# Row groups, blocks and one ones-product in the small products of an eight-core decoder step

## The chip, the cores and the metric

The kernel runs on the eight cores of one Trainium2 chip. All cores run the same program on their own data. The time is that of the slowest core on the device, in microseconds, as the median of several runs. The profile is one execution of the program, read on its slowest core, core 5.

## What is computed

One inference step of a decoder layer with four parallel gated branches and an MLP, for a prompt of 1024 tokens and for 8 sample sequences of 8 tokens that share the weights. All is float32. Cut to what matters here:

```python
proj = rms_norm(x) @ w_in          # (qa, fa, ia, ga, qb, kb, vb, ob, igb, fgb, bc, cc, xc, ad, gd, gates)
# branch a, HGRN2: S_t = diag(f_t) S_{t-1} + k_t v_t^T,  o_t = S_t^T q_t,  k_t = 1 - f_t
scores = einsum('blhd,bmhd,blmhd->bhlm', q, k, exp(cum_l - cum_m))     # causal
# branch b, mLSTM, stabilised by a running maximum m_t
qk  = einsum('blhd,bmhd->blmh', q, k) * w                               # w = exp(d - m_t), causal
num = qk @ v + w_inter * (q @ c)
den = qk.sum(axis=2) + w_inter * (q @ n)
h   = num / maximum(abs(den), exp(-m_t))
c_new, n_new = decay * c + (w_state * k)^T v,  decay * n + sum(w_state * k)
# branches c and d: short gated convolution, Conformer convolution with layer norm
merged = sum over branches of sigmoid(gates) * (o_branch @ w_branch)
x = x + merged @ w_out;  x = x + relu(rms_norm(x) @ w_up)**2 @ w_down;  y = rms_norm(x)
```

## The kernel before

Each core owns 128 prompt tokens and one sample sequence of 8 tokens, T = 136 columns in all, with features on the partitions. It also computes what the 896 tokens ahead of its own (its history) leave in the states. The weights come as units of 128x2048 elements (1 MB) through a ring of buffers, four at first and nine from the unit `qa` on. Each engine runs one program in the order of the list ITEMS; semaphores tie the engines together. An item `unit` is one projection of 256 output columns: 16 products of 128x128 weights with 136 columns (L526). Four PSUM banks take the results in turn; banks 4 to 7 are for the small products, called side items, which run one at a time: TensorE waits for `side_free` of the one before, and the engine that empties the banks waits for `side_done`.

The stages in time: projections of the own tokens and of the convolutions; the history part (`fa_hist`, then `tile` for ia, kb and vb), whose products are split in a high and a low part, three products each (L532 to L534), the low parts of the weights made by VectorE (`w_lo`, semaphore `w_lo_done`, asked for at every k at L632 and L643); then, from about 263 to 384 us, the sixteen gate units and the last eight projections, one side item behind each; then the branches, `w_out`, `w_up` and `w_down`.

The side items that are touched:

- `rows_cols` (L620): fourteen transposes of 4 rows by 128 columns, from `hc` and `h_rstd` in turn, into banks 6 and 7. `h_rstd` holds the same row in every partition.
- `a_level` i, i from 0 to 7 (L684): for each of 4 heads one 128x128 product of `kA` and `qA`. A level is of use only where the key lies in the lower and the query in the upper half of a block of 2^i tokens; VectorE takes those places over with a mask (`copy_predicated` into `scT`, L1349). Levels 0 to 3 have one more product for the sample (L690).
- `b_decay`, `b_inter`, `b_floor` (L735): a row of one value per head and token is to be spread over all 128 partitions. VectorE writes it into `aden` as a diagonal over 4 partitions (`spread_row`), and two products with ones of 4 rows and 272 columns each do the rest, one for banks 6 and 7 each.
- `b_turn_k` and `b_state_s` (L751): keys of the sample, 32 rows, times values spread over the heads (`vbS_h`), two products of 258 columns.
- `b_out` (L757): the denominator as ones times `qn` (272 columns) plus ones times `wT` (256 columns), two of each, and the numerator.

Before `b_out` come, in order, `b_cols`, `b_decay`, level 0, `b_turn_k`, level 1, `b_turn_v`, level 2, `b_score`, level 3, `b_inter`, level 4, `b_floor`, level 5, `b_state`, level 6, `b_state_s`, level 7. `qn` is made by VectorE at `b_inter`, `wT` is finished at `b_score`.

Of the kernel before, what the change touches and what calls it, by code (L numbers as in the profile page):

```python
# [19 lines left out]
ALU = mybir.AluOpType  # L20
# [4 lines left out]
P = 128  # L25
# [3 lines left out]
OWN = SEQ // NCORES  # L29
LS = 8  # L30
T = OWN + LS
HS = 4 * LS
# [11 lines left out]
H = 4  # L44
# [165 lines left out]
SIDE = {it: n for n, it in enumerate([it for it in ITEMS if it[0] in SIDE_KINDS])}  # L210
UNIT_AT = {x: n for n, x in enumerate(UNITS)}
RING = 4
TAIL = UNIT_AT["qa", 0]


# [25 lines left out]
def build(nc, a, o):  # L241
    with ExitStack() as top:
        def sb(stack, name, shape, dt=F32):
            return stack.enter_context(nc.sbuf_tensor(name, shape, dt))
# [3 lines left out]
        def sem(name):  # L248
            if name not in sems:
                sems[name] = top.enter_context(nc.semaphore(name))  # L250
            return sems[name]
# [5 lines left out]
        ones = sb(top, "ones", [P, P])  # L257
# [10 lines left out]
        c_st = sb(top, "c_st", [P, H, P + 2])  # L268
# [8 lines left out]
        ps = top.enter_context(nc.psum_tensor("ps", [P, 8, 512], F32))  # L277
# [48 lines left out]
        with ExitStack() as st:  # L326
            w_more = sb(st, "w_more", [P, EXTRA, UNIT])
            gS = sb(st, "gS", [P, 4 * KT, T])
            merged = sb(st, "merged", [P, KT, T])
            s_end, ss_end = [sb(st, n, [P, H, P]) for n in ("s_end", "ss_end")]  # L330
            c_end, cs_end = [sb(st, n, [P, H, P + 2]) for n in ("c_end", "cs_end")]
            rstd1 = sb(st, "rstd1", [P, T])
            rstd2 = sb(st, "rstd2", [P, T])
            with ExitStack() as mlp:
                mtmp = sb(mlp, "mtmp", [P, 2, 2, T])
                x1 = sb(mlp, "x1", [P, KT, T])
                sq1 = sb(mlp, "sq1", [P, KT, T])
                sqsum = sb(mlp, "sqsum", [P, T])
                hm = sb(mlp, "hm", [P, KT, T])
                u_t = sb(mlp, "u_t", [P, FF // P, T])  # L340
                ur = sb(mlp, "ur", [P, 2, 2, T])
            kA, qA, gaS, scT, oA, sqA, o_a, rA = [sb(st, n, [P, H, T]) for n in
                                              ("kA", "qA", "gaS", "scT", "oA", "sqA", "o_a", "rA")]
            kA_s, vA_s, kB_s, vB_s = [sb(st, n, [P, HS]) for n in ("kA_s", "vA_s", "kB_s", "vB_s")]
            scS = sb(st, "scS", [HS, HS])
            tree = sb(st, "tree", [P, H * T])
            vO, kO, s_in = [sb(st, n, [P, H, P]) for n in ("vO", "kO", "s_in")]
            vS, kS = [sb(st, n, [HS, P]) for n in ("vS", "kS")]
            vS_h = sb(st, "vS_h", [HS, H, P])
            qB, obS, flo, hB, sqB, o_b, rB, qs, aden = [  # L350
                sb(st, n, [P, H, T]) for n in ("qB", "obS", "flo", "hB", "sqB", "o_b", "rB", "qs", "aden")]
            wT, kwO = [sb(st, n, [P, H, P]) for n in ("wT", "kwO")]
            qn = sb(st, "qn", [P, H, T])
            wS = sb(st, "wS", [HS, HS])
            kwS = sb(st, "kwS", [HS, P])
            vbS_h = sb(st, "vbS_h", [HS, H, P + 2])
            rows_s = sb(st, "rows_s", [H, 2, H, LS])
            vbO, c_in = [sb(st, n, [P, H, P + 2]) for n in ("vbO", "c_in")]
            vbS = sb(st, "vbS", [HS, P + 2])
            cols = sb(st, "cols", [P, 2, H])  # L360
            cols_s = sb(st, "cols_s", [HS, 2])
            cdec = sb(st, "cdec", [P, H, 2])
            sgt = sb(st, "sgt", [P, 2, 2, T])
            eps = sb(st, "eps", [P, 1])
# [8 lines left out]
        def pair(b, n=T):  # L373
            return ps[:, b, 0:2 * n].rearrange("p (x n) -> p x n", x=2)

        def heads(b, n=P, m=P):
            return ps[0:m, b, 0:H * n].rearrange("p (h n) -> p h n", h=H)

        def smp(n=HS):
            return ps[0:HS, 7, 0:n]  # L380
# [119 lines left out]
        def _(pe):  # L500
# [79 lines left out]
            for it in ITEMS:  # L580
# [39 lines left out]
                elif kind == "rows_cols":  # L620
                    pe.wait_ge(sem("rows_act"), 2)
                    pe.wait_ge(sem("con_in"), 16)
                    for t in range(NH):
                        pe.transpose(ps[:, 6, t * H:(t + 1) * H], hc[0:H, t * P:(t + 1) * P], ident[0:H, 0:H])
                        mm = pe.transpose(ps[:, 7, t * H:(t + 1) * H], h_rstd[0:H, t * P:(t + 1) * P], ident[0:H, 0:H])
                    side_done(it, mm)
                elif kind == "fa_hist":
                    _, b, half = it
                    wait_bank(it)
                    wait_hist_lo(pe, half)  # L630
                    for k in range(KT):
                        pe.wait_ge(sem("w_lo_done"), 2 * (k // 2) + 2)  # L632
                        c = slice(half * HF, (half + 1) * HF)
                        w = slice(b * P, (b + 1) * P)
                        mm = product(bank(JOB[it])[:, 0:HF], w_hi[:, k, w], w_lo[:, k, w], xh_hi[:, k, c],
                                     xh_lo[:, k, c], k == 0, k == KT - 1)
                    done(it, mm)
                elif kind == "tile":
# [1 line left out]
                    g = ("fa", "ia", "kb", "vb").index(name)  # L640
                    wait_bank(it)
                    for k in range(KT):
                        pe.wait_ge(sem("w_lo_done"), 8 * g + 2 * (k // 2) + 2)  # L643
                        c = slice(t * P, (t + 1) * P)
                        mm = product(bank(JOB[it]), xh_hi[:, k, c], xh_lo[:, k, c], w_hi[:, k, :], w_lo[:, k, :],
                                     k == 0, k == KT - 1)
# [37 lines left out]
                elif kind == "a_level":  # L684
                    pe.wait_ge(sem("a_level"), it[1] + 1)
                    for h in range(H):
                        mm = pe.matmul(heads(6)[:, h, :], kA[:, h, 0:OWN], qA[:, h, 0:OWN], start=True, stop=True)  # L687

                    if 1 << it[1] <= LS:
                        mm = pe.matmul(smp(), kA_s[:, :], qA[:, :, OWN:T], start=True, stop=True)  # L690
# [44 lines left out]
                elif kind in ("b_inter", "b_floor", "b_decay"):  # L735
                    pe.wait_ge(sem("row_spread"), ("b_decay", "b_inter", "b_floor").index(kind) + 1)
                    for j in range(2):
                        mm = pe.matmul(pair(6 + j), ones[0:H, :], aden[0:H, 2 * j:2 * j + 2, :], start=True, stop=True)
                    side_done(it, mm)
                elif kind == "b_score":  # L740
                    wait_evac(pe, ("unit", UNIT_AT["qb", 1]))
# [9 lines left out]
                elif kind == "b_state_s":  # L751
                    pe.wait_ge(sem("v_spread"), 1)
                    for j in range(2):
                        mm = pe.matmul(pair(6 + j, P + 1), kwS[:, :], vbS_h[:, 2 * j:2 * j + 2, 0:P + 1], start=True,
                                       stop=True)
                    side_done(it, mm)
                elif kind == "b_out":  # L757
                    pe.wait_ge(sem("qn"), 1)

                    for j in range(2):  # L760
                        t = slice(2 * j, 2 * j + 2)
                        pe.matmul(pair(4 + j), ones[:, :], qn[:, t, :], start=True, stop=False)
                        pe.matmul(pair(4 + j)[:, :, 0:OWN], ones[:, :], wT[:, t, :], start=False, stop=False)
                    for h in range(H):
                        out = pair(6 + h // 2)[:, h % 2, :]
                        pe.matmul(out[:, 0:OWN], vbO[:, h, 0:P], wT[:, h, :], start=True, stop=False)
# [334 lines left out]
        def _(dve):  # L1101
            links = [0]

            def link(ins):

                links[0] += 1
                ins.then_inc(sem("dve_link"), 1)
                dve.wait_ge(sem("dve_link"), links[0])

            def tt(out, x, y, op):  # L1110
                return dve.tensor_tensor(out, x, y, op)  # L1111
# [4 lines left out]
            def ts(out, x, s0, s1, op0, op1):  # L1116
                return dve.tensor_scalar(out, x, s0, s1, op0, op1)
# [4 lines left out]
            def free_side(ins):  # L1122
                ins.then_inc(sem("side_free"), 1)

            def spread(v, shape):
                return v.broadcast_to(shape)
# [208 lines left out]
            def level(it):  # L1335
# [10 lines left out]
                if i == 1:  # L1346
                    dve.wait_ge(sem("levels_in"), 16)
                mask = lvm[:, i - 1, :].rearrange("p (o n) -> p o n", o=1)
                ins = dve.copy_predicated(scT[:, :, 0:P], spread(mask, [P, H, P]), heads(6))  # L1349
                if 2 * s <= LS:  # L1350
                    ins = dve.copy_predicated(scS[:, :], lvm[0:HS, i - 1, 0:HS], smp())
                free_side(ins)
# [21 lines left out]

            def spread_row(row):

                shape = [H, H, T]
                tt(aden[0:H, :, :], spread(row[:, :].rearrange("p (o n) -> p o n", o=1), shape),
                   spread(ident[0:H, 0:H].rearrange("p (h o) -> p h o", o=1), shape), ALU.mult) \
                    .then_inc(sem("row_spread"), 1)  # L1380

            def pack_few(few, v):
                return dve.tensor_copy(few[:, :].rearrange("p (h n) -> p h n", h=H), v[:, :, OWN:T])
# [1 line left out]
            def spread_values(v, out, n):  # L1385

                dve.wait_ge(sem("v_turned"), n)
                shape = [HS, H, v.shape[1]]
                tt(out, spread(v.rearrange("p (o n) -> p o n", o=1), shape), spread(head_of, shape), ALU.mult) \
                    .then_inc(sem("v_spread"), 1)  # L1390
# [17 lines left out]
            for it in ITEMS:  # L1408
# [144 lines left out]
                    dve.tensor_copy(cols[:, :, :], ps[:, 6, 0:2 * H].rearrange("p (j h) -> p j h", h=H))  # L1553
                    free_side(dve.tensor_copy(cols_s[:, :], smp(2)))
                elif kind == "b_inter":
                    spread_values(vbS[:, 0:P + 1], vbS_h[:, :, 0:P + 1], 1)
                    wait_side(dve, it)
                    spread_row(floor_row)
                    wait_evac(dve, ("unit", UNIT_AT["qb", 0]))
# [6 lines left out]

                    dve.wait_ge(sem("side_free"), SIDE[it] + 1)
                    dve.wait_ge(sem("states_in"), 32)
                    tt(qn[:, :, 0:OWN], qs[:, :, 0:OWN], spread(c_st[:, :, P:P + 1], [P, H, OWN]), ALU.mult)
                    tt(qn[:, :, OWN:T], qs[:, :, OWN:T], spread(c_in[:, :, P:P + 1], [P, H, LS]), ALU.mult) \  # L1570
                        .then_inc(sem("qn"), 1)
                elif kind == "b_decay":
# [17 lines left out]
                elif kind == "b_turn_k":  # L1590
                    wait_side(dve, it)
                    tt(kwO[:, :, :], heads(6), spread(cols[:, 1, :].rearrange("p (h o) -> p h o", o=1), [P, H, P]),
                       ALU.mult)
                    free_side(ts(kwS[:, :], smp(P), cols_s[:, 1:2], None, ALU.mult, ALU.bypass))
                elif kind in ("b_state", "b_state_s"):
                    wait_side(dve, it)
                    j, old, new = (0, c_st, c_end) if kind == "b_state" else (1, c_in, cs_end)
# [176 lines left out]
```

## Time and profile before

| | |
|---|---|
| median of the runs | 555.21 us (lowest 554.67) |
| the profiled execution | 555.83 us, its span 554.0 us on core 5 (552.1 to 554.0 over the cores) |
| TensorE busy | 540.0 us, 97% |
| weight loads of TensorE | 503.6 us, 91%, beside the matmuls |
| VectorE, ScalarE, GpSimdE busy | 229.8 (41%), 126.4 (23%), 20.0 us (4%) |
| granted clock of TensorE | 0.995 of full speed |
| DMA | 99.1 MB, 179 GB/s over the span |

In the profile PE is TensorE's matmuls, PEld its weight loads, DVE VectorE, ACT ScalarE, SP the queue that issues DMAs. A float32 product shows as two records. Lengths of matmul records overlap, since they are pipelined; the pace of TensorE is read from the starts. L numbers are lines of the kernel before.

### The profile page before, as it was taken

The numbers are of one execution on the slowest core, as the hardware profiler recorded it, in microseconds if no ns is written. First come the engines' busy times: TensorE is split into PE (matmuls) and PEld (weight loads), VectorE is DVE, ScalarE is ACT, GpSimd is POOL, SyncE is SP. The second block draws the span as 40 slices with busy tenths as digits, with TensorE's granted clock in tenths as the row PEclk, the third lists the DMA queues.
The fourth block names the chain that finished last, engine by engine and source line by source line (L and its number), as shares of the span: only waits on it lengthen the run. The fifth ranks groups of instructions, "written<-read, shape, count | busy, mean of one in ns | idle before, by whom it ended". The sixth has DMA issues, their size and how long they took to land.

```text
span 554.0 us, 9056 instructions; the slowest of 8 cores (552.1 to 554.0 us)
## 1 busy us (share of the span) xinstructions
PE 540.0 (97%) x3890; PEld 503.6 (91%) x3890; DVE 229.8 (41%) x518; ACT 126.4 (23%) x227; POOL 20.0 (4%) x27
## 2 busy tenths in 40 slices
PE   4999999999999999999999999999999999999995
PEld 4999789988888889888999999999999999999995
DVE  2335956998887627000332412454643310000024
ACT  2237867740031114010211010132001100000001
POOL 0033420000000000000000000000000000000000
PEclk9999999999999999999999999999999999999999
DMA  8999600350002100400799866464799888888911
GB/s 210 332 316 328 237 1 0 106 199 1 1 1 103 50 0 1 153 0 1 240 336 342 334 208 227 151 247 160 247 292 332 270 283 293 283 284 274 253 17 41
DMA packets 19815, 99.10 MB, mean 179 GB/s; under 512 B 1940, under 2 KB 7452, under 8 KB 8896
## 3 DMA queue, kind: packets, MB, share of 16 engines
q1 hardware_dynamic: 19776, 98.53, 53.9%
q8 instruction: 31, 0.51, 0.4%
q14 instruction: 8, 0.07, 0.0%
HBM read 96.22 MB, written 2.30 MB: 178 GB/s over the span
## 4 chain that ended last, share of the span: by engine, by line
PE 84%; DVE 7%; ACT 5%; issue 2%; DMA 2%; SPq 0%; DVEq 0%; ACTq 0%
PE ps L526 38%; PE ps L809 8%; PE ps L532 7%; PE ps L534 7%; PE ps L533 7%; PE ps L787 5%; PE ps L822 3%; DVE w_lo L1111 2%; DMA w_raw<-in_wts 2%; PE ps L687 1%; PE ps L674 1%; PE ps L662 1%; DVE h_rstd L1424 1%; ACT L983 1%; ACT dec L986 1%
## 5 line engine op out<-in xcount | busy, mean ns | idle before, releaser
L526 PE MATMUL ps<-ho,w_raw 128*128 128x136 f32 (+2 forms) x896 | 110.1, 281 | 0.0
L526 PEld LDWEIGHTS ps<-ho,w_raw 128*128 128x128 f32 x896 | 107.2, 189 | 2.6 <-issue 2.2
L532 PE MATMUL ps<-w_hi,xh_hi 128*128 128x512 f32 x168 | 67.0, 399 | 0.0
L534 PE MATMUL ps<-w_hi,xh_lo 128*128 128x512 f32 x168 | 65.5, 390 | 0.0
L533 PE MATMUL ps<-w_lo,xh_hi 128*128 128x512 f32 x168 | 65.4, 389 | 0.0
L526 PE MATMUL ps<-ho,w_more 128*128 128x136 f32 x384 | 47.1, 280 | 0.0
L526 PEld LDWEIGHTS ps<-ho,w_more 128*128 128x128 f32 x384 | 45.3, 189 | 1.3 <-issue 1.1
L1111 DVE TENSOR_TENSOR u_t<-ps,ur 128x272 f32<-128x272 f32 x16 | 7.1, 442 | 88.0 <-ACT ur L900 88.0
L534 PEld LDWEIGHTS ps<-w_hi,xh_lo 128*128 128x128 f32 x168 | 31.5, 188 | 6.7
L533 PEld LDWEIGHTS ps<-w_lo,xh_hi 128*128 128x128 f32 x168 | 31.6, 188 | 6.1
L532 PEld LDWEIGHTS ps<-w_hi,xh_hi 128*128 128x128 f32 x168 | 31.6, 188 | 6.0
L1114 DVE SCALAR_TENSOR_TENSOR y_d<-e_d,par,y_d 128x166 f32<-128x166 f32 x120 | 36.9, 384 | 0.0
L526 PE MATMUL ps<-sq,w_more 128*128 128x136 f32 x256 | 31.0, 279 | 0.0
L526 PEld LDWEIGHTS ps<-sq,w_more 128*128 128x128 f32 x256 | 30.2, 190 | 0.0
L900 ACT ACTIVATE ur<-ps 128x272 f32<-128x272 f32 x16 | 6.4, 397 | 93.1 <-PE ps L526 93.1
L809 PE MATMUL ps<-u_t,w_more 128*128 128x136 f32 x224 | 27.1, 279 | 0.0
L809 PEld LDWEIGHTS ps<-u_t,w_more 128*128 128x128 f32 x224 | 26.5, 190 | 0.0
L532 PE MATMUL ps<-xh_hi,w_hi 128*128 128x448 f32 x64 | 23.7, 370 | 0.0
L533 PE MATMUL ps<-xh_lo,w_hi 128*128 128x448 f32 x64 | 23.4, 365 | 0.0
L534 PE MATMUL ps<-xh_hi,w_lo 128*128 128x448 f32 x64 | 23.4, 365 | 0.0
L1114 DVE SCALAR_TENSOR_TENSOR xh_lo<-xh_raw,par,xh_hi 128x448 fp32r<-128x448 f32 x16 | 17.5, 1146 | 9.7 <-PE ps L601 9.7
L1111 DVE TENSOR_TENSOR w_lo<-w_raw,w_hi 128x512 fp32r<-128x512 f32 x32 | 19.6, 686 | 0.6 <-ACT w_hi L837 0.5
(334 smaller groups left out, 706.1 us busy)
## 6 DMA issues: line engine op xcount, KB each, us to landing
w_raw<-in_wts SPq DMA_DIRECT2D x49, 1024.0 KB, 6.7
w_more<-in_wts SPq DMA_DIRECT2D x36, 1024.0 KB, 6.2
xh_raw<-in_x_hist SPq DMA_DIRECT2D x4, 896.0 KB, 12.4
w_raw<-in_wts SPq DMA_DIRECT2D x4, 256.0 KB, 7.0
xo<-in_x_own SPq DMA_DIRECT2D x2, 334.0 KB, 4.8
x<-in_x_own SPq DMA_DIRECT2D x1, 544.0 KB, 9.2
out_y<-x SPq DMA_DIRECT2D x2, 204.0 KB
out_conf<-e_d SPq DMA_DIRECT2D x1, 392.0 KB
```

What stands on the lines that cost most here:

```text
L526: mm = pe.matmul(bank(JOB[it])[:, x * n:(x + 1) * n], w[:, k, x * P:(x + 1) * P], src[:, k, 0:n], start=k == 0, stop=k == nk - 1)
L532: pe.matmul(out, lh, rh, start=first, stop=False)
L533: pe.matmul(out, lh, rl, start=False, stop=False)
L534: return pe.matmul(out, ll, rh, start=False, stop=last)
L662: mm = pe.matmul(ps[:, 4, c], kd[:, t % 2, c], vt[:, t % 2, c], start=t == 0 and h == 0, stop=t == NH - 1, skip_group_check=True)
L674: mm = pe.matmul(ps[:, 4 + h // 2, h % 2 * (P + 1):(h % 2 + 1) * (P + 1)], kw[:, t, h * P:(h + 1) * P], va[:, t % 2, h, 0:P + 1], start=t ...
L787: mm = pe.matmul(bank(JOB[it])[:, x * T:(x + 1) * T], w[:, k, c:c + P], src[:, k, :], start=k == 0, stop=k == FT - 1)
L809: mm = pe.matmul(total(n), w[:, k, n * P:(n + 1) * P], u_t[:, 2 * i + k, :], start=i == 0 and k == 0 and n < 3, stop=False, skip_group_che ...
L822: mm = pe.matmul(total(n), w[:, k, n % 2 * P:(n % 2 + 1) * P], u_t[:, 24 + k, :], start=False, stop=k == KT - 1, skip_group_check=True)
L900: act.activation(ur[:, p % 2, :, :], src, ACT.Relu).then_inc(sem("relu"), 1)
L1111: return dve.tensor_tensor(out, x, y, op)
L1114: return dve.scalar_tensor_tensor(out, x, sc, y, op0, op1)
```

## The change

Five edits of the program; its tables and the order of the items stay.

```diff
+LEVEL_PARTS = {6: ((slice(0, 32), slice(32, 64)), (slice(64, 96), slice(96, 128))), 7: ((slice(0, 64), slice(64, 128)),)}
...
+            kwS = sb(st, "kwS", [2 * HS, P])
+            vbS_h = sb(st, "vbS_h", [2 * HS, H // 2, P + 2])
...
 TensorE, rows_cols
-                        mm = pe.transpose(ps[:, 7, t * H:(t + 1) * H], h_rstd[0:H, t * P:(t + 1) * P], ident[0:H, 0:H])
+                        mm = pe.transpose(ps[:, 7, t * H:(t + 1) * H], h_rstd[HS:HS + H, t * P:(t + 1) * P],
+                                          ident[HS:HS + H, HS:HS + H])
 TensorE, fa_hist and tile
-                        pe.wait_ge(sem("w_lo_done"), 2 * (k // 2) + 2)
+                        if (b, half) == (0, 0) and k % 2 == 0:
+                            pe.wait_ge(sem("w_lo_done"), k + 2)
...
-                        pe.wait_ge(sem("w_lo_done"), 8 * g + 2 * (k // 2) + 2)
+                        if t == 0 and k % 2 == 0:
+                            pe.wait_ge(sem("w_lo_done"), 8 * g + k + 2)
 TensorE, a_level
-                        mm = pe.matmul(heads(6)[:, h, :], kA[:, h, 0:OWN], qA[:, h, 0:OWN], start=True, stop=True)
+                        for k, q in LEVEL_PARTS.get(it[1], ((slice(0, OWN), slice(0, OWN)),)):
+                            mm = pe.matmul(heads(6)[k, h, q], kA[:, h, k], qA[:, h, q], start=True, stop=True)
 TensorE, b_inter, b_floor, b_decay
-                        mm = pe.matmul(pair(6 + j), ones[0:H, :], aden[0:H, 2 * j:2 * j + 2, :], start=True, stop=True)
+                        r = slice(32 * j, 32 * j + H)
+                        mm = pe.matmul(pair(6 + j), ones[r, :], aden[r, 2 * j:2 * j + 2, :], start=True, stop=True)
 TensorE, b_state_s
-                        mm = pe.matmul(pair(6 + j, P + 1), kwS[:, :], vbS_h[:, 2 * j:2 * j + 2, 0:P + 1], start=True,
-                                       stop=True)
+                        r = slice(j * HS, (j + 1) * HS)
+                        mm = pe.matmul(pair(6 + j, P + 1), kwS[r, :], vbS_h[r, :, 0:P + 1], start=True, stop=True)
 TensorE, b_out
                         pe.matmul(pair(4 + j), ones[:, :], qn[:, t, :], start=True, stop=False)
-                        pe.matmul(pair(4 + j)[:, :, 0:OWN], ones[:, :], wT[:, t, :], start=False, stop=False)
 VectorE, a_level
-                ins = dve.copy_predicated(scT[:, :, 0:P], spread(mask, [P, H, P]), heads(6))
+                if i in LEVEL_PARTS:
+                    for k, q in LEVEL_PARTS[i]:
+                        ins = dve.tensor_copy(scT[k, :, q], heads(6)[k, :, q])
+                else:
+                    ins = dve.copy_predicated(scT[:, :, 0:P], spread(mask, [P, H, P]), heads(6))
 VectorE, spread_row
-                shape = [H, H, T]
-                tt(aden[0:H, :, :], ...)
+                shape = [H, 2, T]
+                for j in range(2):
+                    h = slice(2 * j, 2 * j + 2)
+                    ins = tt(aden[32 * j:32 * j + H, h, :], spread(row[:, :].rearrange("p (o n) -> p o n", o=1), shape),
+                             spread(ident[0:H, h].rearrange("p (h o) -> p h o", o=1), shape), ALU.mult)
+                ins.then_inc(sem("row_spread"), 1)
 VectorE, b_inter (vbS_h is spread in two halves, to partitions 0 to 31 and 32 to 63, likewise) and
-                    tt(qn[:, :, 0:OWN], qs[:, :, 0:OWN], spread(c_st[:, :, P:P + 1], [P, H, OWN]), ALU.mult)
+                    link(tt(qn[:, :, 0:OWN], qs[:, :, 0:OWN], spread(c_st[:, :, P:P + 1], [P, H, OWN]), ALU.mult))
+                    tt(qn[:, :, 0:OWN], qn[:, :, 0:OWN], wT[:, :, :], ALU.add)
 VectorE, b_turn_k
-                    free_side(ts(kwS[:, :], smp(P), cols_s[:, 1:2], None, ALU.mult, ALU.bypass))
+                    ts(kwS[0:HS, :], smp(P), cols_s[:, 1:2], None, ALU.mult, ALU.bypass)
+                    free_side(ts(kwS[HS:2 * HS, :], smp(P), cols_s[:, 1:2], None, ALU.mult, ALU.bypass))
```

On TensorE, from `b_state_s` through level 7 into `b_out`, this stands before (each row is a run of equal products, output, inputs and columns):

```order
L754 MATMUL ps<-vbS_h,kwS 128x258 x2
L526 MATMUL ps<-ho,w_more 128x136 x16
L687 MATMUL ps<-qA,kA 128x128 x4
L526 MATMUL ps<-ho,w_more 128x136 x16
L762 MATMUL ps<-qn,ones 128x272
L763 MATMUL ps<-wT,ones 128x2x128
L762 MATMUL ps<-qn,ones 128x272
L763 MATMUL ps<-wT,ones 128x2x128
L766 MATMUL ps<-wT,vbO 128x128
```

And at the same place of the change, whose lines are numbered anew:

```order
L763 MATMUL ps<-vbS_h,kwS 128x258 x2
L529 MATMUL ps<-ho,w_more 128x136 x16
L694 MATMUL ps<-qA,kA 64x64 x4
L529 MATMUL ps<-ho,w_more 128x136 x16
L770 MATMUL ps<-qn,ones 128x272 x2
L773 MATMUL ps<-wT,vbO 128x128
```

The two products with `wT` are gone, level 7 is four products of 64x64, and level 6, two units earlier, is eight of 32x32. The number of products in `b_state_s` and in the three spreads stays; only the partitions that they read differ.

On VectorE at `b_inter` this stands before:

```order
L1111 TENSOR_TENSOR vbS_h<-vbS,con 32x4x129
L1111 TENSOR_TENSOR aden<-floor_row,con 4x544
L1563 COPY cdec<-ps 128x4
L1111 TENSOR_TENSOR qs<-ps,qB 128x272
L1563 COPY cdec<-ps 128x4
L1111 TENSOR_TENSOR qs<-ps,qB 128x272
L1111 TENSOR_TENSOR qn<-qs,c_st 128x4x128
L1111 TENSOR_TENSOR qn<-qs,c_in 128x4x8
L1349 COPY_PREDICATED scT<-lvm,ps 128x4x128
```

And in the change:

```order
L1118 TENSOR_TENSOR vbS_h<-vbS,con 32x2x129 x2
L1118 TENSOR_TENSOR aden<-floor_row,con 4x272 x2
L1582 COPY cdec<-ps 128x4
L1118 TENSOR_TENSOR qs<-ps,qB 128x272
L1582 COPY cdec<-ps 128x4
L1118 TENSOR_TENSOR qs<-ps,qB 128x272
L1118 TENSOR_TENSOR qn<-qs,c_st 128x4x128
L1118 TENSOR_TENSOR qn<-qn,wT 128x4x128
L1118 TENSOR_TENSOR qn<-qs,c_in 128x4x8
L1360 COPY_PREDICATED scT<-lvm,ps 128x4x128
```

Each spread is two instructions of half the length, and `qn` takes one more addition.

## Rows read from the trace of the kernel before

**Rows 1.** Windows: us, busy us (and instructions) of each engine, TensorE clock, DMA share.

```profile
core 5: us, PE busy (x) PEld busy (x) DVE busy (x) ACT busy (x) POOL busy (x), PEclk, DMA share, GB/s
16.50:122.20 105.70, 105.34 (x704) 94.36 (x703) 71.70 (x107) 64.76 (x106) 19.10 (x19) 1.00 0.56 185
122.20:263.00 140.80, 140.78 (x753) 121.10 (x754) 68.22 (x185) 24.78 (x42) 0.00 (x0) 1.00 0.09 35
263.00:532.00 269.00, 268.89 (x2267) 263.88 (x2266) 76.67 (x185) 30.99 (x66) 0.19 (x3) 1.00 0.79 261
```

**Rows 2.** Chain that ended last, in time: start us, length us, what.

```profile
51.46 0.38 ACT fA L877
...
110.20 0.62 ACT w_hi L837
...
121.02 1.10 DVE dec L1111
```

**Rows 3.** Timeline of TensorE near 117 and 122 us: start, length, instruction.

```profile
116.69 0.39 PE L534 MATMUL ps<-w_hi,xh_lo 128*128 128x512 f32 x1
116.92 0.39 PE L532 MATMUL ps<-w_hi,xh_hi 128*128 128x512 f32 x1
117.15 0.39 PE L533 MATMUL ps<-w_lo,xh_hi 128*128 128x512 f32 x1
...
122.22 0.66 PE L654 MATMUL ps<-con,dec 128*128 128x128 f32 x4 [0.38 <-DVEq L1467]
```

**Rows 4.** The same timeline from 315 to 340 us.

```profile
315.22 3.87 PE L526 MATMUL ps<-ho,w_raw 128*128 128x136 f32 x32
319.02 1.18 PE L738 MATMUL ps<-aden,ones 4*128 4x272 f32 x4
320.13 3.97 PE L526 MATMUL ps<-ho,w_raw 128*128 128x136 f32 x32
323.94 1.05 PE L687 MATMUL ps<-qA,kA 128*128 128x128 f32 x8
324.83 3.87 PE L526 MATMUL ps<-ho,w_more 128*128 128x136 f32 x32
328.55 1.05 PE L748 MATMUL ps<-vbO,kwO 128*128 128x129 f32 x8
...
337.84 1.13 PE L754 MATMUL ps<-vbS_h,kwS 32*128 32x258 f32 x4
338.90 3.97 PE L526 MATMUL ps<-ho,w_more 128*128 128x136 f32 x32
```

**Rows 5.** Chain of waits, first of two equal pieces in b_out.

```profile
347.93 0.43 PE ps L763 x2
```

**Rows 6.** Timeline of TensorE around L690, 275 to 278 us.

```profile
275.94 1.05 PE L687 MATMUL ps<-qA,kA 128*128 128x128 f32 x8
276.92 0.25 PE L690 MATMUL ps<-qA,kA_s 128*32 128x32 f32 x2
277.10 3.97 PE L526 MATMUL ps<-ho,w_raw 128*128 128x136 f32 x32
```

**Rows 7.** Timeline of TensorE at L607; then rows_cols in the groups by form.

```profile
46.87 0.65 PE L607 MATMUL ps<-ho,wif 128*32 128x136 f32 x16
47.44 3.98 PE L526 MATMUL ps<-ho,w_raw 128*128 128x136 f32 x32
...
L624 PE MATMUL ps<-con,hc 4*128 4x4 f32 x7 | 1.0, 201 | 0.0
```

**Rows 8.** Timeline of VectorE: last piece of b_decay, qn, the next level.

```profile
274.38 0.35 DVE L1114 SCALAR_TENSOR_TENSOR wS<-ps,cols_s,con 32x16 f32<-32x16 f32 x2
...
312.21 0.69 DVE L1111 TENSOR_TENSOR qn<-qs,c_st 128x512 f32<-128x512 f32 x1
...
315.42 0.74 DVE L1349 COPY_PREDICATED scT<-lvm,ps 128x512 f32<-128x512 uint8 x1 [2.42 <-PE ps L687]
```

**Rows 9.** DMA issues: times issued, size, median us to landing.

```profile
w_raw<-in_wts SPq DMA_DIRECT2D x49, 1024.0 KB, 6.7
```

More of the change, by code:

```diff
@@ L354, in build @@
             wS = sb(st, "wS", [HS, HS])
-            kwS = sb(st, "kwS", [HS, P])
-            vbS_h = sb(st, "vbS_h", [HS, H, P + 2])
+            kwS = sb(st, "kwS", [2 * HS, P])
+            vbS_h = sb(st, "vbS_h", [2 * HS, H // 2, P + 2])
             rows_s = sb(st, "rows_s", [H, 2, H, LS])
@@ L1375, in spread_row @@
             def spread_row(row):
-                shape = [H, H, T]
-                tt(aden[0:H, :, :], spread(row[:, :].rearrange("p (o n) -> p o n", o=1), shape),
-                   spread(ident[0:H, 0:H].rearrange("p (h o) -> p h o", o=1), shape), ALU.mult) \
-                    .then_inc(sem("row_spread"), 1)
+                shape = [H, 2, T]
[4 more added lines that the diff above has]
+                ins.then_inc(sem("row_spread"), 1)
             def pack_few(few, v):
@@ L1555, in _ @@
                 elif kind == "b_inter":
-                    spread_values(vbS[:, 0:P + 1], vbS_h[:, :, 0:P + 1], 1)
+                    dve.wait_ge(sem("v_turned"), 1)
+                    for j in range(2):
+                        shape = [HS, 2, P + 1]
+                        ins = tt(vbS_h[j * HS:(j + 1) * HS, :, 0:P + 1],
+                                 spread(vbS[:, 0:P + 1].rearrange("p (o n) -> p o n", o=1), shape),
+                                 spread(head_of[:, 2 * j:2 * j + 2, :], shape), ALU.mult)
+                    ins.then_inc(sem("v_spread"), 1)
                     wait_side(dve, it)
```

## The prediction

> **What bounds the kernel now.** I read the busy time by stage first [rows 1]. From 16.5 us to 532 us TensorE is busy for 515.0 of 515.5 us at the full granted clock, while VectorE and ScalarE work for 217 and 121 us of it, added up over the three stretches. So nearly everywhere an instruction taken off TensorE is worth its own length, and nothing else is worth anything. The exception is found in the chain of waits [rows 2]: from 51.46 to 122.22 us it names ScalarE and VectorE, not TensorE, and the timeline shows TensorE waiting 0.38 us at 122.22 for the last decay of VectorE (L1467) before its transposes L654 [rows 3]. TensorE was busy before that too, so two chains arrive there 0.38 us apart. Whatever TensorE saves ahead of 122.22 only lengthens this wait. What it saves behind 122.22 moves all that follows. Third I read TensorE's own pace, item by item, between 263 and 384 us, where the small products stand between projection units.
>
> **The prices.** A float32 product appears as two records. The records of 256 columns take 0.43 us for two, so 0.215 each or 0.84 ns a column [rows 5]; those of 128 columns take 0.111 (323.94 to 324.83, eight records) [rows 4]. A whole unit of 32 records takes 3.72 us between products of its own shape (324.83 to 328.55) [rows 4]. Beside a product of few rows it is longer: the unit ahead of L738 takes 3.80, the unit behind it 3.81, and L738 itself 1.11, where four records of 272 columns at 0.84 ns make 0.91 [rows 4]. So one change into the shape 4 by 128 and back costs 0.08 + 0.20 + 0.09 = 0.37 us on top of the columns. Narrow outputs pay alike [rows 6]: the eight records of L687 take 0.98 instead of 0.89 ahead of L690, the two records of L690 (32 columns, 0.028 each) take 0.18 instead of 0.06, and the unit behind them I take as 0.09 longer again: 0.30 us.
>
> **The change, part by part.**
>
> *One ones-product.* b_out drops two products of wT, 0.43 us each [rows 5]: **-0.86 us**, certain, on the path. The sum goes to VectorE as one more tt of 128x512 behind b_inter. Its sister qn took 0.69 us, started at 312.21, and VectorE was next needed at 315.42 [rows 8]; the qn product is not run before 347 us. With 0.8 us more (the tt and a link) VectorE ends near 313.8. It costs nothing; without this cover it would cost 0.8.
>
> *Row groups for b_decay, b_inter and b_floor.* The second product of each pair reads rows 32 to 35 and so stands in another part of the array than the first. No product of before does this with rows. The nearest row does it with columns: L607 runs sixteen records of 136 columns on four column groups in 0.57 us (46.87 to 47.44) [rows 7], where one after another they would take 1.86 (0.116 each, from the 3.72 unit). That is nearly four at once. If two row groups overlap likewise, each of the three products needs two steps of 0.228 instead of four and saves 0.457: **-1.37 us**. The shape changes stay. Bounds: nothing saved, and 1.37.
>
> *Row groups for b_state_s.* The same with 258 columns: 1.06 us now (337.84 to 338.90) [rows 4], that is 4 x 0.217 + 0.20; two steps fewer save **-0.43 us**; bounds 0 and 0.43. The second kwS and the two half spreads on VectorE are of 0.1 to 0.2 us each. The tightest place is b_decay: VectorE frees the side banks at 274.73 (274.38 + 0.35) [rows 8] and L687 starts at 275.94 [rows 6]. TensorE will come 0.46 earlier and VectorE up to 0.2 later, which leaves 0.5 us.
>
> *Wide levels by blocks.* Levels 6 and 7 each take 0.89 us now, with no change of shape around them. Afterwards they pay the 0.30 of a narrow shape. Level 7: eight records of 64 columns at half of 0.111 make 0.44, in all 0.74, a gain of 0.15; if such a record costs as much as a whole one, 0.89 + 0.30, a loss of 0.30. I take **-0.10**, near the gain, since L607's narrow records go at 0.036 on the mean [rows 7]. Level 6: sixteen records of 32 columns on two column groups. Two at once: 0.22 + 0.30, a gain of 0.37. One after another: 0.45 + 0.30, a gain of 0.14. At 0.036 each: 0.87, a gain of 0.02. I take **-0.20**. VectorE's copies become smaller than the predicated ones and lie in its idle time.
>
> The Trainium skill speaks against a larger gain here: "TensorE: Matmul & The Clock Gate", section "Wait — 56ns, not 53.3ns?", has a floor of about 25 ns from start to start, however few the columns. By it level 6 would be an estimated 16 x 0.025 + 0.30 = 0.70 us, a gain of 0.19; by overlap at the pace of the columns it would be 0.37, and the total 2.95 or 3.13.
>
> *Row groups in rows_cols.* Fourteen small transposes in about 1.0 us [rows 7] may go up to twice as fast. They run ahead of 122.22, so the gain, at most 0.5, goes into the wait of 0.38: **0**.
>
> *Waits for low parts.* The step from L534 to the waiting L532 takes 0.23 us, and that from L532 to L533 without a wait takes 0.23 as well (116.69, 116.92, 117.15) [rows 3]. The wait is looked at while the matmul ahead still streams, so its removal is worth **0**. The first tile, where the parts are made, keeps its waits.
>
> *Sum:* 0.86 + 1.37 + 0.43 + 0.20 + 0.10 = 2.96 us. Its bounds are 0.86 + 0 + 0 + 0.02 - 0.30 = 0.58 and 0.86 + 1.37 + 0.43 + 0.37 + 0.15 = 3.18. The profiled execution took 555.83 us, so it would take 552.9; that execution lies 0.6 above the median 555.21, and against the median the forecast is **552.3 us**. Nothing later takes the gain back: weights are asked for when a unit's slot is freed, so they move along, and land 6 to 7 us after [rows 9], while a slot is used again nine units of 3.7 us later.
>
> **The rivals.**
>
> *Passes in order.* The two records of a product may have to start in order, so that only the last of the first product and the first of the second overlap: three steps instead of two. Each pair then saves one step, 3 x 0.228 + 0.217 = 0.90 instead of 1.80, and the total is 2.06: 553.2 us. Against it: L607's sixteen records would not fit into 0.57 us in such an order. The Trainium skill ("TensorE: Matmul & The Clock Gate", section "Part 3: Packing small matmuls") gives 3.07 times for four row groups, not four times. An estimate by that, 1.30 times the ideal, would save 1.26 on the four pairs, between this case and mine, 552.8 us.
>
> *No overlap by rows.* Both products use all 128 columns, so they could share an output path; L607 shows disjoint columns only. Then 0.86 + 0.14 + 0.10 = 1.10: 554.1 us.
>
> *Each change of row or column group costs like a change of shape* (slower). A drain and an exposed load inside a product are 0.20 [rows 4]; at 0.19 a change the four pairs pay 0.76, level 6 with seven changes 1.33 less its 0.14, rows_cols with thirteen changes 2.47 less the 0.38 of slack, and 0.96 is gained: 0.76 + 1.19 + 2.09 - 0.96 = 3.1 slower, 558.3 us. It decides from about 0.06 us a change (24 of them against 1.10 + 0.38). L607 changes its column group at every record and pays nothing like it.
>
> *The change does less than it says:* a later engine takes the place, for example VectorE behind b_decay once the 0.5 us of slack is used up; then some of the 2.96 is lost at one place, about 555 us at the worst.
>
> **How the numbers follow.** Overlap by rows as forecast 0.66, passes in order 0.12, no overlap 0.10, drains 0.06, lost later 0.06. The likeliest gives 552.3. The sum's bounds give 552.0 to 554.6; the executions shown (lowest 554.67, profiled 555.83) spread over 1.2 us, of which I put 1.0 on each side: 551.0 to 555.6. That takes in all cases but the drains and what may lie outside all of them. A measurement of this kernel can tell about 2%, 11 us, from no change, and every case lies inside that: within 2% 0.97, faster 0.01, slower 0.02.
>
> **What would show it.** Right: in the profile afterwards a b_floor, b_inter and b_decay of about 0.65 us from start to the next unit and a b_state_s of 0.63, their records starting in pairs; level 6 near 0.6 to 0.7 with longer units on both sides; b_out shorter by 0.86; tile steps of 0.23 as before; a wait at L654 grown from 0.38 by what rows_cols saved. Wrong: pairs of 1.11 as before, or longer; a wait of TensorE for VectorE between 263 and 384 us that was not there; or a stretch from 122 us to the end that is not shorter by 2 to 3 us.

## The result, and the profile after

The changed kernel takes 552.21 us (median of 4 runs, 551.91 to 552.85), the kernel before beside it 555.21 us (554.67 to 556.02). The ratio is 0.9946, 95% interval [0.9929, 0.9964]: a gain of 3.0 us or 0.5%. That lies inside the 2% that count as no change, but the interval lies below 1. The forecast was 552.3 us. The profiled execution took 552.02 us, its span is 550.2 us on core 7.

The total mixes the gain with what happens ahead of the first product with `ho`, where TensorE waits for its first weights: on the eight cores of the changed kernel that product starts at 18.63 to 19.84 us. So the gain is read from stretches of the trace. From the first transpose of `dec` to the first product of `o_c` the kernel before takes 261.26 us (122.22 to 383.48 on core 5), the changed one 258.17 (121.16 to 379.33 on core 7); over the eight cores it is 261.16 to 261.29 and 258.11 to 258.23. From `o_c` to the last product of `w_down` it is 163.56 us in both. So all of the gain, 3.1 us, arises behind `dec` and before `o_c`, nothing later gives it back, and the 2.96 of the sum stands against 3.05 to 3.1. Within it, `dec` to `b_cols` is 144.47 and 144.43 us, and `b_cols` to `o_c`, where all the items with a gain lie, 116.79 and 113.74. One execution of the kernel before (652.94 us), all those of eight of the eleven kernels below and a few of the other three had a lower granted clock on some cores (in the eight on cores 4 to 7, about 0.87), so these totals are not used, and in the eight this stretch is read on core 0 or 1, which agree in it to 0.02 us.

The timeline of TensorE on core 7 of the changed kernel (start, length, instruction) has at the places of [rows 3 and 4]:

```profile
106.69 0.22 PE L627 MATMUL ps<-con,hc 4*128 4x4 f32 x1
106.69 0.22 PE L628 MATMUL ps<-con,h_rstd 4*128 4x4 f32 x1
...
107.22 7.68 PE L529 MATMUL ps<-ho,w_raw 128*128 128x136 f32 x64
...
117.05 0.39 PE L536 MATMUL ps<-w_lo,xh_hi 128*128 128x512 f32 x1
117.28 0.39 PE L537 MATMUL ps<-w_hi,xh_lo 128*128 128x512 f32 x1
117.50 0.39 PE L535 MATMUL ps<-w_hi,xh_hi 128*128 128x512 f32 x1
...
121.16 0.66 PE L660 MATMUL ps<-con,dec 128*128 128x128 f32 x4 [0.78 <-DVEq L1480]
...
317.02 0.73 PE L746 MATMUL ps<-aden,ones 4*128 4x272 f32 x4
317.68 3.97 PE L529 MATMUL ps<-ho,w_raw 128*128 128x136 f32 x32
...
326.98 3.87 PE L529 MATMUL ps<-ho,w_more 128*128 128x136 f32 x32
330.78 0.45 PE L694 MATMUL ps<-qA,kA 128*32 128x32 f32 x16
331.16 3.97 PE L529 MATMUL ps<-ho,w_more 128*128 128x136 f32 x32
335.06 0.70 PE L763 MATMUL ps<-vbS_h,kwS 32*128 32x258 f32 x4
335.70 3.98 PE L529 MATMUL ps<-ho,w_more 128*128 128x136 f32 x32
339.60 0.68 PE L694 MATMUL ps<-qA,kA 128*64 128x64 f32 x8
340.21 3.98 PE L529 MATMUL ps<-ho,w_more 128*128 128x136 f32 x32
344.02 1.08 PE L770 MATMUL ps<-qn,ones 128*128 128x272 f32 x4
344.94 0.27 PE L773 MATMUL ps<-wT,vbO 128*128 128x128 f32 x1
```

Read from start to next start: `b_floor` takes 0.66 us where it took 1.11, `b_state_s` 0.64 where it took 1.06, level 6 0.38 and level 7 0.61 where a level took 0.89 [rows 4], and the denominators 0.92 us, without the two pieces of 0.43 [rows 5]. The step into the tile's first product, which waited before, is 0.22 as the one ahead of it is 0.23. In `rows_cols` the two transposes of a pair now start together. In the kernel before they came one after another (timeline of TensorE, core 5):

```profile
107.75 0.22 PE L624 MATMUL ps<-con,hc 4*128 4x4 f32 x1
107.83 0.20 PE L625 MATMUL ps<-con,h_rstd 4*128 4x4 f32 x1
...
108.70 7.68 PE L526 MATMUL ps<-ho,w_raw 128*128 128x136 f32 x64
```

So `rows_cols` went from 0.95 to 0.53 us, and the wait at the `dec` transposes grew from 0.38 [rows 3] to 0.78: nearly all of its gain is there as idle time. From the first product with `ho` to that transpose it is 101.39 us before (20.83 to 122.22, core 5) and 101.38 after (19.78 to 121.16, core 7). The stretch behind shows the same full TensorE as [rows 1] (window, us, PE and PEld busy, then the other engines):

```profile
263.00:532.00 269.00, 268.89 (x2296) 263.94 (x2296) 78.08 (x192) 31.18 (x67) 0.00 (x0) 1.00 0.82 261
```

VectorE's extra addition at `b_inter` found its cover, as its timeline shows (against [rows 8]):

```profile
311.23 0.69 DVE L1118 TENSOR_TENSOR qn<-qn,wT 128x512 f32<-128x512 f32 x1
313.42 0.73 DVE L1360 COPY_PREDICATED scT<-lvm,ps 128x512 f32<-128x512 uint8 x1 [1.40 <-PE ps L694]
```

It is idle for 1.40 us before the next level where it was for 2.42.

### The profile page after: what moved, and what is told of

Same layout as the page of the kernel before. It is cut to its first block, busy times and chain, and to the rows that moved or that the text cites. A ratio compares the mean times of both kernels' runs of the same rounds, so it can differ in the third digit from the quotient of the medians.

```text
span 550.2 us, 9053 instructions; the slowest of 8 cores (548.8 to 550.2 us)
## 1 busy us (share of the span) xinstructions
PE 535.4 (97%) x3894; PEld 499.5 (91%) x3894; DVE 231.4 (42%) x525; ACT 126.3 (23%) x227; POOL 20.0 (4%) x27
## 4 chain that ended last, share of the span: by engine, by line
PE 85%; DVE 7%; ACT 5%; issue 2%; DMA 1%; DVEq 0%; SPq 0%; ACTq 0%
PE ps L529 39%; PE ps L816 8%; PE ps L535 7%; PE ps L537 7%; PE ps L536 7%; PE ps L794 5%; PE ps L829 3%; DVE w_lo L1118 2%; PE ps L549 1%; PE ps L680 1%; PE ps L668 1%; DMA w_raw<-in_wts 1%; PE ps L694 1%; DVE h_rstd L1437 1%; ACT L990 1%
```

## The experiments

The kernels are read in the stretch from `b_cols` to `o_c`. This table has the start of its first and of its last product in the timeline of TensorE:

| kernel | core | `b_cols` | `o_c` | us between |
|---|---|---|---|---|
| before | 5 | 266.69 | 383.48 | 116.79 |
| changed | 7 | 265.59 | 379.33 | 113.74 |
| x1_rows | 0 | 266.61 | 381.62 | 115.01 |
| x2_ones | 0 | 265.39 | 381.33 | 115.94 |
| x3_levels | 1 | 264.08 | 380.47 | 116.39 |
| x4_waits_cols | 0 | 267.23 | 384.02 | 116.79 |
| x5_three_waits | 0 | 265.21 | 382.00 | 116.79 |
| x9_work_ahead | 0 | 265.21 | 378.95 | 113.74 |
| x10_work_behind | 0 | 267.31 | 381.72 | 114.41 |
| x7_blocks | 0 | 266.75 | 377.97 | 111.22 |
| x6_four_groups | 0 | 264.13 | 377.25 | 113.12 |
| x8_both | 6 | 267.24 | 377.84 | 110.60 |
| x11_spread_behind | 1 | 267.14 | 377.52 | 110.38 |

**Each part alone, on the kernel before.** First the row groups of the three spreads and of `b_state_s`:

```diff
-pe.matmul(pair(6 + j), ones[0:H, :], aden[0:H, 2 * j:2 * j + 2, :], start=True, stop=True)
+r = slice(32 * j, 32 * j + H)
+pe.matmul(pair(6 + j), ones[r, :], aden[r, 2 * j:2 * j + 2, :], start=True, stop=True)
 (kwS and vbS_h in b_state_s likewise)
```

> The kernel before with the row groups of b_decay, b_inter, b_floor and b_state_s alone. Measured by the stretch from the first transpose of dec to the first product of o_c, 261.26 us before and 258.17 after the whole change. Theory (two row groups run side by side): each of the three spreads takes about 0.66 us to the next unit instead of 1.11, b_state_s 0.64 instead of 1.06, the stretch is 1.8 us shorter, 259.5. Rival (the passes start in order): 0.9 shorter, 260.4. Rival (what shortened those places was the shorter levels and b_out beside them): 1.11 and 1.06 stay, 261.3.

Timeline of TensorE, core 0:

```profile
318.04 0.73 PE L739 MATMUL ps<-aden,ones 4*128 4x272 f32 x4
318.69 3.98 PE L526 MATMUL ps<-ho,w_raw 128*128 128x136 f32 x32
...
336.40 0.70 PE L756 MATMUL ps<-vbS_h,kwS 32*128 32x258 f32 x4
337.03 3.98 PE L526 MATMUL ps<-ho,w_more 128*128 128x136 f32 x32
```

0.65 and 0.63 us; the stretch is 1.78 shorter, where 1.80 was priced. The overlap can be seen in the single records: in `b_floor` the first records of the two products start 7 ns apart, and the second records 0.33 us later, again 7 ns apart. In the kernel before the four start one after another, the last three 0.23 us apart. Of the rivals, passes in order wanted 0.90 here, and no overlap nothing. Both fall.

Then the ones-product alone:

```diff
-pe.matmul(pair(4 + j)[:, :, 0:OWN], ones[:, :], wT[:, t, :], start=False, stop=False)
+tt(qn[:, :, 0:OWN], qn[:, :, 0:OWN], wT[:, :, :], ALU.add)      # VectorE, b_inter
```

> The kernel before with the one ones-product alone: VectorE adds wT to qn, b_out drops two products. Theory: the stretch from the first transpose of dec to the first product of o_c is 0.86 us shorter, 260.4, and TensorE waits nowhere for qn. Rival (the added work on VectorE frees the side banks late and something waits): less than 0.86, with a wait of TensorE for VectorE between 263 and 384 us.

```profile
346.02 1.08 PE L762 MATMUL ps<-qn,ones 128*128 128x272 f32 x4
346.93 0.38 PE L765 MATMUL ps<-wT,vbO 128*128 128x128 f32 x2
```

0.91 us (timeline of TensorE, core 0), and the stretch is 0.85 shorter. Then the levels:

```diff
-pe.matmul(heads(6)[:, h, :], kA[:, h, 0:OWN], qA[:, h, 0:OWN], start=True, stop=True)
+for k, q in LEVEL_PARTS.get(it[1], ((slice(0, OWN), slice(0, OWN)),)):
+    pe.matmul(heads(6)[k, h, q], kA[:, h, k], qA[:, h, q], start=True, stop=True)
```

> The kernel before with levels 6 and 7 by blocks alone. Theory (records of both column groups of level 6 run side by side, each level pays 0.26 to 0.30 for its narrow shape): level 6 gains 0.34, level 7 gains 0.10, the stretch from the first transpose of dec to the first product of o_c is 0.44 shorter, 260.8. The forecast had 0.20 and 0.10, 261.0. Rival (records of level 6 one after another): gains of 0.14 and 0.10, 261.0; its sixteen records then take 0.45 and not 0.25.

```profile
330.63 0.45 PE L691 MATMUL ps<-qA,kA 128*32 128x32 f32 x16
331.01 3.98 PE L529 MATMUL ps<-ho,w_more 128*128 128x136 f32 x32
...
339.88 0.68 PE L691 MATMUL ps<-qA,kA 128*64 128x64 f32 x8
340.49 3.98 PE L529 MATMUL ps<-ho,w_more 128*128 128x136 f32 x32
```

Level 6 takes 0.38 us (timeline of TensorE, core 1) and the stretch is 0.40 shorter, not 0.2 or 0.3. The sixteen records of level 6 start in pairs, 7 ns apart, a pair every 0.032 us: its two blocks run side by side. The three parts add up: 1.78 + 0.85 + 0.40 = 3.03, and the whole change has 3.05.

**The parts priced at nothing.** The waits and the row groups of `rows_cols` alone, and, as the opposite, 464 more waits in the kernel before:

```diff
 x4_waits_cols
-    pe.wait_ge(sem("w_lo_done"), 2 * (k // 2) + 2)
+    if (b, half) == (0, 0) and k % 2 == 0:
+        pe.wait_ge(sem("w_lo_done"), k + 2)
 x5_three_waits: the wait ahead of each of the three products of every k
+    pe.wait_ge(sem("w_lo_done"), n)
     pe.matmul(out, lh, rl, start=False, stop=False)
+    pe.wait_ge(sem("w_lo_done"), n)
```

> The kernel before with the waits for low parts in first tiles alone, and the row groups of rows_cols. Theory (a wait already met costs TensorE nothing, and what is saved ahead of the first transpose of dec goes into the wait for VectorE there): the stretch from that transpose to the first product of o_c stays at 261.2 to 261.3, the wait grows from 0.38 to about 0.78, steps of the tiles stay 0.227. Rival (the waits cost): with 168 waits fewer by 0.01 us each the stretch would be up to 1.5 shorter.

> The kernel before with a wait for low parts at each of the three products of a step instead of at the first alone: 464 waits more. Theory (a wait that is met is looked at while the matmul ahead streams): the steps of the tiles stay 0.227 us, the stretch from the first transpose of dec to the first product of o_c stays 261.2 to 261.3. Rival (a wait costs some ns of TensorE): 10 ns each would make the stretch 3.4 us longer, 264.6.

```profile
116.90 0.39 PE L532 MATMUL ps<-w_hi,xh_hi 128*128 128x512 f32 x1
117.12 0.39 PE L534 MATMUL ps<-w_lo,xh_hi 128*128 128x512 f32 x1
117.35 0.39 PE L536 MATMUL ps<-w_hi,xh_lo 128*128 128x512 f32 x1
...
120.84 0.33 PE L656 MATMUL ps<-con,dec 128*128 128x128 f32 x1 [0.38 <-DVEq L1469]
```

With a wait ahead of each of these products the steps are still 0.22 and 0.23 us (x5, timeline of TensorE, core 0), and `dec` to `b_cols`, which holds most of the tiles, is 144.37 us against 144.47. A wait that is already met costs TensorE nothing here. In x4 the stretch behind `b_cols` is unchanged too (116.79 us), but the wait of 0.78 us that was expected at the `dec` transposes is not there. From 113 to 128 us the granted clock of cores 0 and 1 was 0.81 of full speed in that execution, with TensorE busy all through; the steps of the tiles were 0.26 us, TensorE reached the transposes after VectorE, and `dec` to `b_cols` took 145.24 us. So x4 does not show where the gain of `rows_cols` goes. That part rests on the changed kernel's own rows above and on the next pair: three products of no use, put into the changed kernel once ahead of the wait (in `rows_cols`) and once behind it (at level 4).

```diff
+for _ in range(3):
+    pe.matmul(ps[:, 4, 0:P], ones[:, :], ident, start=True, stop=True)
```

> The changed kernel with three products of 128x128 more in rows_cols, whose result nothing reads: 0.67 us of TensorE ahead of the first transpose of dec. Theory (VectorE's chain ends last there, TensorE has 0.78 us of slack): the wait at that transpose shrinks from 0.78 to about 0.1, and the time from the first unit with ho to that transpose stays (about 101.4 us). Rival (TensorE's own work sets that place too): it arrives 0.6 later and the wait stays.

> The changed kernel with the same three products at level 4, behind the first transpose of dec, whose result nothing reads. Theory (behind that place TensorE alone sets the pace): the stretch from that transpose to the first product of o_c grows by 0.67 us, from 258.17 to 258.84. Rival (other engines end last there too, and TensorE has slack): less than half of it.

Timeline of TensorE, core 0, ahead (x9) and behind (x10):

```profile
120.78 0.66 PE L662 MATMUL ps<-con,dec 128*128 128x128 f32 x4 [0.16 <-DVEq L1482]
```

```profile
314.04 0.83 PE L693 MATMUL ps<-con,ones 128*128 128x128 f32 x6
314.71 1.06 PE L696 MATMUL ps<-qA,kA 128*128 128x128 f32 x8
```

The same 0.67 us of work shrinks the wait from 0.78 to 0.16 and moves nothing when it stands ahead (from the first product with `ho` to the transpose 101.40 us, where the changed kernel has 101.38), and lengthens `b_cols` to `o_c` by 0.67 (113.74 to 114.41) when it stands behind. The stretch that x10 was to be read in, from `dec` to `o_c`, came out at 259.62 us instead of 258.84: x10 and x7, next, have the same granted clock of 0.81 from 113 to 128 us as x4, and `dec` to `b_cols` is 145.21 and 145.29 us there. Behind `b_cols` their clock is full. So what decides is on which side of the wait at 121 us an instruction lies.

**Further the same way.** Levels 1 to 5 as four blocks of 32 by 32, on four column groups (blocks of up to 32 tokens lie in them):

```diff
-for k, q in LEVEL_PARTS.get(it[1], whole):
+blocks32 = tuple((slice(32 * b, 32 * b + 32),) * 2 for b in range(4))
+for k, q in LEVEL_PARTS.get(it[1], blocks32 if it[1] else whole):
```

> The changed kernel with levels 1 to 5 by four blocks of 32 by 32 on four column groups, too. Theory (records of different column groups run side by side, 0.03 us a step): a level's 32 records take 0.25 instead of 0.89, levels 1 to 3, which change shape anyway, gain about 0.67 each, levels 4 and 5 0.37 each, the stretch from the first transpose of dec to the first product of o_c is 2.7 us shorter than 258.17, 255.4. Rival (a floor of 25 ns from start to start over all groups): 0.8 us for 32 records, gains of 0.09 and losses of 0.21, 258.3. Rival (what is gained makes VectorE late for the next level): part of it, with waits of TensorE for VectorE between 270 and 340 us.

```profile
284.87 0.46 PE L696 MATMUL ps<-qA,kA 128*32 128x32 f32 x32
285.15 0.23 PE L699 MATMUL ps<-qA,kA_s 128*32 128x32 f32 x2
...
311.68 0.46 PE L696 MATMUL ps<-qA,kA 128*32 128x32 f32 x32
312.06 3.98 PE L529 MATMUL ps<-ho,w_raw 128*128 128x136 f32 x32
```

Thirty-two records go in 0.28 us (timeline of TensorE, core 0). Levels 1 to 3, which had a narrow shape behind them anyway, gain 0.64 each, levels 4 and 5 gain 0.30 each, together the 2.52 measured behind `b_cols`, where 2.7 was expected. The records start in fours, 7 ns apart, and four follow every 0.032 us.

Four row groups of one head each, in four banks, for the spreads and `b_state_s`:

```diff
-for j in range(2): r = slice(32 * j, 32 * j + H)
-    pe.matmul(pair(6 + j), ones[r, :], aden[r, 2 * j:2 * j + 2, :], start=True, stop=True)
+for h in range(H): r = slice(32 * h, 32 * h + H)
+    pe.matmul(ps[:, 4 + h, 0:T], ones[r, :], aden[r, h, :], start=True, stop=True)
 (kwS and vbS_h likewise; VectorE writes aden, kwS and vbS_h in four pieces; the reads of the four banks follow)
```

> The changed kernel with one head per row group: b_decay, b_inter, b_floor and b_state_s as four products on four row groups into four banks. Theory (four row groups run side by side as two do): two steps of 0.116 instead of 0.228, each place another 0.23 shorter (0.43 to the next unit instead of 0.66), the stretch from the first transpose of dec to the first product of o_c 0.9 shorter than 258.17, 257.3. Rival (two at a time, by a limit of what leaves the array): as after the change, 258.2. Rival (more pieces on VectorE, 0.2 to 0.4 us each, come late for the next level): TensorE waits behind b_decay.

Timeline of TensorE, core 0, then that of VectorE:

```profile
268.46 0.51 PE L749 MATMUL ps<-aden,ones 4*128 4x136 f32 x8
268.90 3.97 PE L532 MATMUL ps<-ho,w_raw 128*128 128x136 f32 x32
272.83 1.16 PE L697 MATMUL ps<-qA,kA 128*128 128x128 f32 x8
273.92 0.25 PE L700 MATMUL ps<-qA,kA_s 128*32 128x32 f32 x2
```

```profile
270.15 1.20 DVE L1121 TENSOR_TENSOR aden<-wint_row,con 4x136 f32<-4x136 f32 x4
271.38 1.13 DVE L1124 SCALAR_TENSOR_TENSOR wT<-ps,cols,con 128x128 f32<-128x128 f32 x4
272.42 0.35 DVE L1124 SCALAR_TENSOR_TENSOR wS<-ps,cols_s,con 32x16 f32<-32x16 f32 x2
```

At the same place of the changed kernel, core 7:

```profile
270.58 3.97 PE L529 MATMUL ps<-ho,w_raw 128*128 128x136 f32 x32
274.39 1.05 PE L694 MATMUL ps<-qA,kA 128*128 128x128 f32 x8
```

```profile
271.62 0.87 DVE L1118 TENSOR_TENSOR aden<-wint_row,con 4x272 f32<-4x272 f32 x2
...
273.56 0.35 DVE L1121 SCALAR_TENSOR_TENSOR wS<-ps,cols_s,con 32x16 f32<-32x16 f32 x2
```

A spread takes 0.44 us instead of 0.66, and `b_state_s` 0.43, in sum 0.87, as expected. But only 0.62 arrives (0.992 of the kernel before, [0.9905, 0.9935]): the unit ahead of level 0 takes 3.93 us to the next start instead of 3.81, and the first eight records of level 0 take 1.09 instead of 0.98. VectorE seems to be the one that is late: its four spreads take 1.20 us where the two took 0.87, they stand ahead of the read of the banks, and the banks come free at 272.77, just before level 0 starts. The last run below puts that to the test. First the two edits together:

> The changed kernel with both: four row groups and levels 1 to 7 by blocks. Theory (the gains lie in different places and add up): the stretch from the first transpose of dec to the first product of o_c 3.6 us shorter than 258.17, 254.6, and the time 6.7 us below the kernel before, a ratio of 0.988. Rival (the items come closer together and VectorE, which frees the side banks, is late): less, with waits of TensorE for VectorE.

110.60 us behind `b_cols`, a gain of 3.14 on the changed kernel, which is the sum of the two measured gains, the late level 0 included, and less than the 3.6 expected; 550.5 us in all, 0.9899 of the kernel before, [0.9883, 0.9916]. Last, in this kernel with both, the spreads moved behind the read of the banks:

```diff
-spread_row(wint_row)
 for h in range(H):
     stt(wT[:, h, :], ...)
 ...
 free_side(ins)
+spread_row(wint_row)
```

> The kernel with four row groups and with levels 1 to 5 by blocks, with one edit on VectorE: in b_decay the four spreading multiplications of wint_row go behind the read of the decay's four banks and its hand-back of the side half, where they stood ahead of it. In the kernel with four groups level 0 began with a wait: the unit ahead of it took 3.93 us from start to start where the changed kernel has 3.81, and the eight products of level 0 took 1.09 where it has 0.98. Theory A (the four spreads, 1.20 us where the two took 0.87, hold up the read of the banks): the read begins about 1.2 us earlier, the 0.23 us go, and the stretch from b_cols to the first product of o_c is 110.60 - 0.23 = 110.37 us, the ratio to the kernel before about 0.9895. Theory B (the stall is TensorE's own, from four tiles of rows in turn): 110.60 as before the edit, ratio 0.990. Theory C (b_inter or a level's first rows is now late, since the spreads and kA's work change places on VectorE): over 110.60.

Timeline of TensorE, core 1, then that of VectorE:

```profile
271.91 3.97 PE L532 MATMUL ps<-ho,w_raw 128*128 128x136 f32 x32
275.73 0.49 PE L699 MATMUL ps<-qA,kA 128*128 128x128 f32 x3
```

```profile
274.20 0.35 DVE L1126 SCALAR_TENSOR_TENSOR wS<-ps,cols_s,con 32x16 f32<-32x16 f32 x2
274.49 1.19 DVE L1123 TENSOR_TENSOR aden<-wint_row,con 4x136 f32<-4x136 f32 x4
```

The banks are read by 274.55, 1.2 us before level 0, the unit ahead is back at 3.82, and the stretch is 110.38, 0.22 shorter. Theory A holds: VectorE's spreads ahead of the read were what held up level 0. In all it is 549.83 us, 0.9884 of the kernel before, [0.9857, 0.9912]. Its interval overlaps that of x8_both, so that it is the faster of the two rests on the stretch.

## Why the prediction was right, and where it was off

The total is right, and so are the mechanism and most terms; two terms were mis-sized. That the median meets the forecast to 0.1 us is partly luck: the executions spread over about 1 us, and the sum is itself 0.1 low.

- **Ones-product, -0.86:** 0.86 in the changed kernel (1.78 to 0.92), 0.85 alone. Its cover on VectorE was there.
- **Row groups in the spreads, -1.37, and in `b_state_s`, -0.43:** 3 x 0.45 and 0.42; alone 1.78 together. The step taken from L607's column groups to row groups, for which no row existed, held. By the estimate from the Trainium skill ("TensorE: Matmul & The Clock Gate", section "Part 3: Packing small matmuls") the four pairs would have saved an estimated 1.26; the runs do not agree, with 1.78. With four groups a spread takes 0.44 us; if 0.20 of that is still the change of shape, 0.24 is left against 0.91 in one piece, 3.8 times, where the section has 3.07 for products of 512 columns.
- **Level 6, -0.20: mis-sized.** The step that failed is the value between its bounds. I took it from L607's mean of 0.036 a record and near 0.045, as if narrow records had a pace of their own. Measured are 0.38 us and 0.18 to 0.19 more on the units beside it, a gain of 0.32, near the bound of 0.37 for two at once. A pair of records starts every 0.032 us, a little above the 0.028 that the bound had; so it is two at once, and the sign that I named, a level 6 of 0.6 to 0.7 us with longer units beside it, was too high (0.38, with its neighbours 0.57). The Trainium skill's floor of about 25 ns (section "Wait — 56ns, not 53.3ns?" of the same page), by which the gain would be an estimated 0.19, does not hold for these records on several column groups: x7_blocks has 32 of them in 0.28 us.
- **Level 7, -0.10:** 0.61 us and 0.20 beside it, a gain of 0.08. Eight records at half length and 0.30 for the shape would have been 0.74; it is 0.81, so the price that I took for the shape, 0.30, was a little low here.
- **`rows_cols` and the waits, 0:** `rows_cols` gained 0.42, and the wait took nearly all of it, 0.38 to 0.78; x9 and x10 show which side of the wait counts. The waits cost nothing (x5).
- **The rivals:** passes in order and no overlap fall with x1_rows; drains at a change of group fall with `rows_cols`, where thirteen such changes left it 0.42 faster, and with the pairs that start 7 ns apart. "Lost later" did not occur in the change, where the banks come free 0.48 us before level 0 starts (273.56 + 0.35 = 273.91, and 274.39). With four groups it did occur, at the very place and from the slack that I had named.

Against the measured 3.03 to 3.05 the sum of 2.96 is low by the 0.12 of level 6, less 0.02 each of level 7 and of the spreads.

## What to carry to other kernels

Where TensorE is full, give small products partitions of their own (rows from 0, 32, 64 or 96) or output columns of their own, as here with a bank or two for each row group: they then run side by side, two or four at a time, and only the change of shape stays, 0.3 to 0.4 us for an item and the units beside it. Whether two row groups can share a bank was not tried. Before counting the gain, look which engine empties the banks, and put its other work behind the read; and look for the wait that joins two chains, since a gain ahead of it is worth nothing. Waits that are met early can stay.

## What was new about the hardware

- Thirty-two narrow records (32 columns, four column groups) take 0.28 us, less than 9 ns each (x7_blocks), and sixteen on two groups about the same, while eight of 128 columns take 0.89: in each group a record starts every 0.032 us, with two groups as with four.
- Two float32 products on two row groups, each over all 128 columns of the array, run at the same time: both write 272 columns to all partitions in the time of one (x1_rows). The two transposes of a pair in `rows_cols` start within 10 ns.
- The time of the first `dec` transpose differs by 1.2 us over the cores of one execution (120.0 to 121.2), while the stretch behind it agrees to 0.12; differences of total time under a microsecond say little. The stretch from `b_cols` to `o_c` agrees to 0.02 on the cores read here, as long as the granted clock inside it is the same.
